# First norm taken from token rows, last gate moved into the expert rows, last gathers in one run

### Which function is being tuned?

```python
silu_c = jax.nn.silu(c)
for layer in range(DEPTH):
    mod_l = jnp.split((silu_c @ w_mod[layer] + b_mod[layer])[:, None, :], 6, axis=-1)
    a_lat = _rmsnorm(h_lat, g_mix[layer]) * (1 + mod_l[1]) + mod_l[0]
    p_lat = jnp.split(a_lat @ w_in[layer], SPLIT_AT, axis=-1)
    ...
    h_lat = h_lat + mod_l[2] * (jnp.concatenate([o[1] for o in outs], axis=-1) @ w_out[layer])
    f_lat = (_rmsnorm(h_lat, g_ffn[layer]) * (1 + mod_l[4]) + mod_l[3]).reshape(-1, d_model)
    y_lat = _hier_moe(f_lat, *moe_p)        # two experts per token, rows weighted and summed
    h_lat = h_lat + mod_l[5] * y_lat.reshape(bsz, n_lat, d_model)
return h_lat
```

### What was edited?

At the start, ScalarE takes each token's sum of squares from the token rows as they arrive (`accum_out`), six columns instead of 768 are rooted and inverted, a diagonal matrix per tile is multiplied by ones on TensorE to spread the roots over partitions, and DVE multiplies hT by them out of PSUM. The column sums over squares are gone from layer 0. The scale and shift of the even chunks is applied by ScalarE, of the odd ones by DVE. The transposes wait for pairs of tiles, not for all six.

At the end, layer 1's gate is spread into a row form (16 small matmuls, two ScalarE copies) while the routing is worked out, DVE multiplies it in as it takes the expert outputs out of PSUM (which ScalarE did), hT is transposed to token rows into all eight PSUM banks right behind the experts, all eight gathers are issued with no wait between them, and two DVE operations per tile give the output rows, which are stored.

```diff
@@ sync
             for t in range(NT):
...
-                sp.dma_start(ar(A_B + t * D, D), src).then_inc(S("x_in"), 16)
+                sp.dma_start(ar(A_B + t * D, D), src).then_inc(S(f"x_in{t // 2}"), 16)
@@ tensor
-            pe.wait_ge(S("x_in"), 16 * NT)
-
+            pe.wait_ge(S("tables_in"), 32)
             for t in range(NT):
+                pe.wait_ge(S(f"x_in{t // 2}"), 32)
...
+            def token_roots():
+
+                pe.wait_ge(S("rs_diag"), 1)
+                pe.wait_ge(S("tok_a"), NT)
+                pe.wait_ge(S("tok_d"), NT)
+                for bk, (a, b) in enumerate(segs(0)):
+                    last = pe.matmul(PS[:, 2 + bk, 0:b - a], ones, rs[:, a:b], start=True, stop=True)
+                last.then_inc(S("rs_ps"), 1)
...
+                if L == LAYERS - 1:
+                    pe.wait_ge(S("ftok_a"), OT0[L] + T)
+                    for c in range(DC):
+                        g = mod4[:, L, 40 + c, 0:1]
+                        pe.matmul(PS[:, c // 4, (c % 4) * P:(c % 4 + 1) * P], bc(g, (0, P)), ident, start=True, stop=True,
+                                  skip_group_check=True)
+                        q = c // 2
+                        last = pe.matmul(PS[32 * q:32 * q + 32, 2, (c % 2) * P:(c % 2 + 1) * P], bc(g, (0, 32)), ident,
+                                         start=True, stop=True, skip_group_check=True)
+                    last.then_inc(S("ftok_ps"), 1)
...
                 if L == 0:
-                    for i in range(MOD_NORM - 1):
+                    for i in range(MOD_NORM):
                         mod_job(i)
                         if i:
                             mod_columns(i - 1)
-                norm_sums(L)
-                if L == 0:
-                    mod_columns(MOD_NORM - 2)
-                    mod_job(MOD_NORM - 1)
+                        else:
+                            token_roots()
                     mod_columns(MOD_NORM - 1)
+                else:
+                    norm_sums(L)
...
-                combine(L)
-            pe.wait_ge(S("h_final"), LAYERS)
+                if L == 0:
+                    combine(L)
             for i, t in enumerate(out_tiles(1)):
-                if i >= 2:
-                    pe.wait_ge(S("tok_a"), NT + i - 1)
-                    pe.wait_ge(S("tok_d"), NT + i - 1)
                 for c in range(DC):
-                    last = pe.transpose(PS[:, 2 * (i % 2) + c // 4, (c % 4) * P:(c % 4 + 1) * P],
-                                        hT[:, c, t * P:(t + 1) * P], ident)
+                    last = pe.transpose(PS[:, 2 * i + c // 4, (c % 4) * P:(c % 4 + 1) * P], hT[:, c, t * P:(t + 1) * P], ident)
                 last.then_inc(S("tok_ps"), 1)
@@ scalar
+            def tokens_in():
+                for t in range(NT):
+                    act.wait_ge(S(f"x_in{t // 2}"), 32)
+                    act.activation(ar(A_RAW, D), ar(A_B + t * D, D), ACT.Square, accum_out=ss[:, t:t + 1]).then_inc(S("sq_x"), 1)
+                    act.wait_ge(S("tok_ps"), t + 1)
+                    act.activation(hT[:, 0:4, t * P:(t + 1) * P], PS[:, 2 * (t % 2), :].rearrange("p (c n) -> p c n", c=4),
+                                   ACT.Copy).then_inc(S("tok_a"), 1)
+                    act.wait_ge(S("sq_x"), t + 1)
+                act.wait_ge(S("var_done"), 1)
+                act.activation(ss[:, 0:NT], ss[:, 0:NT], ACT.Sqrt).then_inc(S("sqrt_done"), 1)
+                act.wait_ge(S("acol_ready"), 1)
+                for c in range(0, DC, 2):
+                    act.wait_ge(S("nrm_x"), c + 1)
+                    for s, a, b in streams(0, N):
+                        last = act.activation(aT[:, c, a:b], aT[:, c, a:b], ACT.Identity,
+                                              scale=acol4[:, 0, 0, c, s:s + 1], bias=mod4[:, 0, c, s:s + 1])
+                    last.then_inc(S("aT_ready"), 1)
@@ vector
+            def token_norm():
+
+                s6 = ss[:, 0:NT]
+                dve.wait_ge(S("sq_x"), NT)
+                dve.tensor_scalar(s6, s6, 1.0 / D, EPS, mul, ALU.add).then_inc(S("var_done"), 1)
...
+                dve.wait_ge(S("sqrt_done"), 1)
+                link(dve.reciprocal(s6, s6))
+                dve.tensor_tensor(rs.rearrange("p (t n) -> p t n", t=NT), bc(ident, (0, NT), (1, P)), bc(s6, (1, NT), (0, P)), mul
+                                  ).then_inc(S("rs_diag"), 1)
+                mod_evac(0)
+                dve.wait_ge(S("rs_ps"), 1)
+                dve.wait_ge(S("tok_a"), NT)
+                for c in range(DC):
+                    dve.tensor_tensor(aT[:, c, :], hT[:, c, :], PS[:, 2:4, :].rearrange("p b n -> p (b n)")[:, 0:N], mul
+                                      ).then_inc(S("nrm_x"), 1)
+                for i in range(1, MOD_NORM):
+                    mod_evac(i)
+                    mod_sum(i - 1)
+                mod_sum(MOD_NORM - 1)
+                mod_scale(0, 0, 4 * MOD_NORM, [0])
+                dve.wait_ge(S("acol_ready"), 1)
+                for c in range(1, DC, 2):
+                    for s, a, b in streams(0, N):
+                        last = dve.tensor_scalar(aT[:, c, a:b], aT[:, c, a:b], acol4[:, 0, 0, c, s:s + 1], mod4[:, 0, c, s:s + 1],
+                                                 mul, ALU.add)
+                    last.then_inc(S("aT_d"), 1)
...
+                def y_gated(g):
+                    k, sub = SUBS[L][g]
+                    dve.wait_ge(S("dn_ps"), g0 + g + 1)
+                    if sub == 0:
+                        dve.wait_ge(S(f"y_out{k % 2}"), 16 + 16 * stores(L, k))
+                    dve.tensor_tensor(ysb(k % 2)[:, sub * 256:(sub + 1) * 256], PS[:, 5 + g % 2, 0:256], gate_sub, mul
+                                      ).then_inc(S("y_a"), 1)
...
+                    else:
+                        dve.tensor_tensor(ysb(par)[:, 0:512], PS[:, 5, :], gate_row[:, 0:512], mul)
+                        dve.tensor_tensor(ysb(par)[:, 512:], PS[:, 6, :], gate_row[:, 512:], mul).then_inc(S("t_dve"), 1)
...
             for i, t in enumerate(out_tiles(1)):
                 dve.wait_ge(S("tok_ps"), NT + i + 1)
...
-                dve.tensor_copy(restok[:, i % 2, 512:], PS[:, 2 * (i % 2) + 1, :]).then_inc(S("tok_d"), 1)
+                dve.wait_ge(S(f"g_in{i}"), 32 * (NT // 2 * (i < 2) + 1))
+                o = restok[:, i, :]
+                link(dve.scalar_tensor_tensor(out=o, in0=y_pair(i, 1), scalar=wtok[:, NT + t:NT + t + 1],
+                                              in1=PS[:, 2 * i:2 * i + 2, :].rearrange("p b n -> p (b n)"), op0=mul, op1=ALU.add))
+                dve.scalar_tensor_tensor(out=o, in0=y_pair(i, 0), scalar=wtok[:, t:t + 1], in1=o, op0=mul, op1=ALU.add
+                                         ).then_inc(S("tok_d"), 1)
@@ gpsimd
-                    if i >= 2:
-                        pool.wait_ge(S("hup"), OT0[L] + i - 1)
+                    if L == 0 and i >= 2:
+                        pool.wait_ge(S("hup"), i - 1)
                     for k in range(TOPK):
                         pool.indirect_dma_start(
-                            out=r12(i, k), out_offset=None, in_=dram["y_rows"],
+                            out=y_pair(i, k) if L else r12(i, k), out_offset=None, in_=dram["y_rows"],
...
-                        ).then_inc(S(f"g_in{i % 2}"), 16)
+                        ).then_inc(S(f"g_in{i if L else i % 2}"), 16)
```

More of the change, by code:

```diff
@@ L313, in sq_base, with nrm_base @@
         def sq_base(L, w):
+            return (DC + STEPS) * L + DC * (w - 1)
+        def nrm_base(L, w):
             return (DC + STEPS) * L + DC * w
@@ L638, in r12, with y_pair @@
             return ar(A_F + 4 * D + (2 * (i % 2) + k) * D, D)
-        restok = ftok
+        restok = ar(A_F, 4 * D).rearrange("p (b n) -> p b n", b=4)
+        gate_sub = ar(M_X + 4 * D + 14 * P, 2 * P)
+        gate_row = rows[:, 0:D]
+        def y_pair(i, k):
+            return ar(M_GU[1] + (2 * i + k) * D, D)
         def win_loads(L, j):
@@ L667, in _ @@
         def _(sp):
-            sp.dma_start(K[:, :], io["consts"]).then_inc(S("consts_in"), 16)
-            sp.dma_start(cols[:, :], io["cols"]).then_inc(S("cols_in"), 16)
+            sp.dma_start(K[:, :], io["consts"]).then_inc(S("tables_in"), 16)
+            sp.dma_start(cols[:, :], io["cols"]).then_inc(S("tables_in"), 16)
             for t in range(NT):
                 src = io["ctx"][0, t * P:(t + 1) * P, :] if t < CT else io["x"][0, (t - CT) * P:(t - CT + 1) * P, :]
-                sp.dma_start(ar(A_B + t * D, D), src).then_inc(S("x_in"), 16)
+                sp.dma_start(ar(A_B + t * D, D), src).then_inc(S(f"x_in{t // 2}"), 16)
             def mod_load(i):
@@ L834, in _ @@
             for i in range(NT - CT):
-                sp.wait_ge(S("tok_a"), NT + i + 1)
                 sp.wait_ge(S("tok_d"), NT + i + 1)
-                sp.dma_start(out[0, i * P:(i + 1) * P, :], restok[:, i % 2, :]).then_inc(S(f"f_out{i % 2}"), 16)
```

(104 more changed lines are left out.)

### Where does the old version spend its time?

The page is one execution under the profiler, slowest core; times in us unless marked ns, Lnnn a source line. Parts: engine busy times, 40 slices in busy tenths (PEclk is TensorE's granted clock), DMA queues, the critical chain, the costliest instruction groups (busy, mean ns, idle before and its releaser), DMA issues.

```text
span 2080.7 us, 36365 instructions
## 1 busy us (share of the span) xinstructions
PE 1833.0 (88%) x15671; PEld 1153.4 (55%) x15671; DVE 794.7 (38%) x1692; ACT 583.0 (28%) x1232; POOL 84.8 (4%) x74
## 2 busy tenths in 40 slices
PE   5999999889899879999995699999799886999773
PEld 3454658666545645555542355468466764555432
DVE  2433457578821521111103442356678233111003
ACT  2213223467611311111110313233577231111100
POOL 0000000100100000000001000000100000000001
PEclk9899999999999879999997799999899997999986
DMA  9541101290252677799986112101000438999953
GB/s 365 200 142 53 31 1 51 73 293 20 81 202 87 260 244 285 258 314 348 385 321 243 42 34 94 31 1 51 21 2 12 153 108 277 368 386 380 388 211 131
DMA packets 198591, 361.38 MB, mean 174 GB/s; under 512 B 12216, under 2 KB 74176, under 8 KB 198176
## 3 DMA queue, kind: packets, MB, share of 16 engines
q1 hardware_dynamic: 175696, 316.31, 42.9%
q0 software_dynamic: 6736, 23.99, 3.6%
q10 hardware_dynamic: 16000, 18.75, 2.5%
HBM read 318.26 MB, written 40.77 MB: 173 GB/s over the span
## 4 chain that ended last, share of the span: by engine, by line
PE 75%; DVE 11%; DMA 5%; ACT 5%; SPq 3%; issue 2%; POOL 0%; ACTq 0%; POOLq 0%; DVEq 0%
PE ps L916 14%; PE ps L1284 14%; PE ps L1307 7%; PE ps L1184 7%; PE ps L901 6%; PE ps L1026 4%; PE ps L1060 3%; PE ps L1085 2%; PE ps L866 2%; PE ps L1344 2%; ACT arena L1628 1%; PE ps L1265 1%; SPq L792 1%; DMA arena<-in_moe_w_up 1%; PE ps L885 1%
## 5 line engine op out<-in xcount | busy, mean ns | idle before, releaser
L1284 PE MATMUL ps<-arena 128*32 128x256 f32 x6080 | 352.9, 385 | 13.2 <-DMA arena<-in_moe_w_up 11.8
L916 PE MATMUL ps<-arena 128*128 128x256 f32 (+2 forms) x1056 | 349.1, 486 | 0.9 <-ACT arena L1502 0.9
L1284 PEld LDWEIGHTS ps<-arena 128*32 128x32 f32 x6080 | 203.1, 112 | 146.4 <-issue 20.5
L916 PEld LDWEIGHTS ps<-arena 128*128 128x128 f32 x1056 | 199.0, 191 | 130.5 <-issue 116.4
L2383 DVE TENSOR_TENSOR arena<-ps,arena 128x128 f32<-128x128 f32 x95 | 27.7, 291 | 495.3 <-ACT arena L1722 495.3
L1307 PE MATMUL ps<-arena 128*32 128x256 f32 x3040 | 183.3, 382 | 1.7 <-DVE arena L2389 1.5
L1184 PE MATMUL ps<-arena 128*128 128x256 f32 (+1 forms) x512 | 143.4, 434 | 2.0 <-DVE arena L2075 2.0
L901 PE MATMUL ps<-arena 128*128 128x256 f32 (+1 forms) x384 | 130.8, 501 | 11.8 <-ACT arena L1441 11.6
L1026 PE MATMUL ps<-arena 32*128 32x256 f32 (+5 forms) x528 | 132.9, 513 | 8.9 <-ACT arena L1628 4.9
L1628 ACT ACTIVATE arena<-ps,att_small 128x768 f32<-128x768 f32 (+2 forms) x160 | 123.1, 772 | 19.7 <-DVE att_small L1994 16.5
L1307 PEld LDWEIGHTS ps<-arena 128*32 128x32 f32 x3040 | 89.9, 110 | 62.3 <-DVE arena L2389 1.8
(11 more groups left out here) (342 smaller groups left out, 2039.1 us busy)
## 6 DMA issues: line engine op xcount, KB each, us to landing
arena<-in_moe_w_gate SPq DMA_DIRECT2D x32, 2048.0 KB
arena<-in_moe_w_up SPq DMA_DIRECT2D x32, 2048.0 KB
arena<-in_moe_w_down SPq DMA_DIRECT2D x32, 2048.0 KB, 13.5
arena<-in_w_mod SPq DMA_DIRECT2D x24, 2048.0 KB, 17.8
y_rows<-zeros_t SPq DMA_DIRECT2D x2, 9216.0 KB
arena<-in_w_in SPq DMA_DIRECT2D x6, 2048.0 KB, 7.9
arena<-in_w_in SPq DMA_DIRECT2D x8, 1024.0 KB, 5.7
y_rows<-arena ACTq DMA_DIRECT2D x76, 96.0 KB
```

The lines of the kernel that those rows point to most:

```text
L916: last = pe.matmul(PS[:, 4 + k % 2, 0:ch[2]], aT[:, c, t * P:(t + 1) * P], wbuf[:, j % 2, c, 0:ch[2]], start=(c == 0), stop=(c == DC - 1))
L1284: last = pe.matmul(PS[32 * q:32 * q + 32, 2 + g % 2, 0:2 * P], xT(k % 2)[:, a:a + SUB], gate_up_cols(r, c, q), start=(c == 0), stop=(c == ...
```

### How long did it take before?

| | before |
|---|---|
| median of 3 runs | 2084.05 us (2080.42 to 2088.05) |
| profiled execution | 2082.55 us, span 2080.7 us |
| busy share PE / DVE / ACT / POOL | 88% / 38% / 28% / 4% |
| first matmul of the input projection | at 57.78 us |
| last indirect store of expert rows done, gathers start | at about 2036 us |
| PE idle before the matmuls that make the slot list, layer 1 (L1241) | 12.6 us, waiting for DVE |

### What was expected?

Between its ends the kernel was taken as bound by TensorE and the expert weight stream; 17 us at the start plus 21 at the end, less about 2 for friction, made 36 us saved: 2048 us, range 2038 to 2062.

### Faster or slower?

New time over old: 0.9839, so faster.

The changed kernel takes 2054.36 us (median of 4 runs), the kernel before 2084.6 us (median of 4 runs beside it; 2084.26 us over 11 runs beside the experiments). The ratio is 0.9839, with a 95% interval of 0.9817 to 0.9861: 33.6 us less, or 2051 us. By the ratio that is 3 us above the predicted 2048 us, by the median 6 us, and both are inside the predicted range. One of the four runs (2087.25 us), and two of the six of the kernel with the start alone (2104.87 and 2109.83 us), were disturbed and are not in the ratios.

A forecast was written before the change was run, and what follows sets the result against it.

The forecast's parts named there:

- The end: From the last gathers to the span's end: the kernel's end falls at about 2059.5 us, 21 us less.
- the first sum: At the end: gathers start at 2036 us, eight at 1.25 us each, last rows landed by 2053.5 us.
- The start: Before the input projection: roots are ready before the weights, w_in lands at 42.5 us; 17 us saved in all.
- The other path: Before the input projection: fourth w_mod block lands at 36 us; its job, copy, transposes and first affine end at about 42.
- the 2.2 us of waiting that the split was to save: At the input projection: its 2.2 us wait for ScalarE's affine goes when two engines share the affine.
- 15.3 us: At the input projection: beginning with the data at 42.5 us instead of 57.8 removes 15.3 us.
- the 2 us for friction: Whole kernel: about 2 us taken off the summed savings of 17 and 21 us.
- the costs: Layer 1: the gate's row form hides in the routing, DVE can take gated outputs, the tail block pays 0.7 us more.
- The strongest rival: Layer 1's experts: DVE's gated outputs hold TensorE and start savings are lost, giving 2087 us; any slower outcome had 0.02.
- The two gated halves of the tail block: Tail block after the experts: costs 0.7 us more because DVE now takes both halves.
- The gate's 16 matmuls: Layer 1's routing: the gate's row form hides in the 12.6 us that TensorE idles there.

### Why was the prediction right, and where it was off?

**The main cause.** TensorE and the stream of weights are busy through the whole middle of the kernel, so the change could only win where TensorE stood still for a chain of small steps, and it did: with the new end alone the kernel took 2064.84 us instead of 2084.26 (ratio 0.9907, 0.9888 to 0.9926), with the new start alone the ratio was 0.9942 (0.9922 to 0.9962), and their product 0.9849 is the 0.9839 of the whole change within the intervals.

**The end was right in mechanism and size.** The prediction let the last gathered rows arrive 17.5 us after the gathers could start, and the span end 6 us later. Measured were 17.4 us (2030.21 to 2047.60) and 5.7 us. That the first sum came out so close is partly luck. It counted eight steps of 1.25 us to the last issue, where there are seven (8.7 us measured), and let the last rows land 7.4 us after their issue, where they took 8.6 us; the two errors cancel. The name of the change points to the eight gathers in a run, but that is the small part: with the third and fourth pair held back until earlier tiles were done, the end took 26.2 us instead of 23.1, so the run brings 3 us on top of the rest. The other 18.5 us of the 21.6 come from what no longer stands behind the gathers: a transpose of 1.97 us and a gating of 2.16 us in every tile, 5.95 us of transposes back at the very end, and copies. The gate became a factor in an operation that takes the expert output out of PSUM anyway, and the residual's transposes (3.71 us) run while the last store is under way.

In the Trainium skill, "DMA: Bandwidth & Descriptors", section "SWDGE vs HWDGE vs iDMA", GpSimd builds the descriptors of its own DMAs in software. The traces agree in so far as a gather keeps POOL busy for 0.94 us and the next follows 1.24 us after it, so eight need 10 us however early their data are there.

**The start was right: transfers set it, on two paths at once.** The prediction took the landing of w_in (21.4 + 21.1 us) as the new start of the projection, 42.5 us. It began at 42.82 us, 15.0 us earlier than before, and its first weight load waited for that transfer. The other path, which the prediction put at about 42 us, ended at the same time: the fourth w_mod block was there at 37.1 us, and its job and the first affine were done at 42.6. With the affine on ScalarE alone w_in landed already at 41.7 us, and the projection still began at 43.47, behind this second path, whose job ran at the slow clock. So w_in alone is not the floor. The long steps that were removed are the column sums (10.5 us of matmuls) and the reciprocal: 4.95 us for 768 columns before, 0.19 us for six after. The Trainium skill, "VectorE: DVE Perf Modes", section "First, the fixed hardware budget", says that DVE does a reciprocal as an iterated division with a repeat count of 8. The trace agrees that it is slow per element: 4.95 us, where a multiplication of the same 128x768 took 0.95 us.

**Wrong: the 2.2 us of waiting that the split was to save.** The prediction took the idle time before the first matmul of the projection, 2.15 us waiting for ScalarE, and added it to the 15.3 us by which the projection begins earlier. Those 15.3 us already hold it, since the wait lies before the first matmul: it was counted twice. Nor does the split shorten it. It is a wait for the first chunk, which needs one affine whoever does the others: 2.16 us after the change, and 2.16 us with the affine on ScalarE alone. That the start still gave 18 us where 17 were predicted is luck: the first 32 matmuls became 2.95 us shorter (13.51 to 10.56 us), which the prediction did not have. This comes from the pace after the first chunk. ScalarE alone hands over a chunk every 1.2 us, and with it alone the matmuls took 12.86 us, the last chunks waiting for it; with both engines they took 10.56 us at full clock in one execution and 12.10 us at clock 0.87 in another. So the split brings 0.8 to 2.3 us, and the more the better the clock is. In the total it does not show: with the affine on ScalarE alone one execution took 2052.37 us, within the 2047.04 to 2055.17 us of the changed kernel.

**Too small: the 2 us for friction.** The gains at the ends are 39.5 us in the profiled pair, and by the ratio 33.6 us are left, so some 6 us are lost where 2 were allowed; in the profiled pair itself it was 12. Saved time did not reach the end in full. Part of this looks systematic. In all four kernels with the new start, ScalarE waited 5.0 to 5.5 us for the last store of expert rows of layer 0, and 3.6 us in the two with the old start; the experts of layer 0 took 326.2 to 326.9 us in the four kernels with the new start, and 325.0 and 325.2 us in the two with the old one. Another part is the granted clock: the 16 matmuls ahead of that store took 7.13 us at clock 1.00 before and 8.78 us at 0.81 in the whole change, and the attention of layer 1 took 247.9 us before and 251.5 after, with 33 and 37 us at the slow level, but 248.6 us in another execution with the same start and the same gate. With the start alone the time fell by 12 us (8 to 16), though the projection's later matmuls stood 16 to 18 us earlier, and with the end alone by 19.4 where the end itself was 22.2 us shorter. What makes the store slower was not found.

**Right: the costs did not show.** DVE took the gated outputs of layer 1's experts without holding TensorE: that stretch is 273.1 us before and after. The strongest rival, 0.6 us of TensorE's time lost in each of some 40 sub-blocks, did not happen. The two gated halves of the tail block, which DVE now takes alone, cost 0.6 us, where the prediction had 0.7: from the last matmul to the issue of the store it is 1.5 us instead of 0.9. The gate's 16 matmuls only just fitted into the wait for the routing: they ran from 1714.1 to 1724.5 us, 10.3 us at the slow clock, and DVE's input for the slot list was ready at 1724.1, so 0.4 us were lost.

### To carry to other kernels

At the tail of a kernel, move everything that does not need the last transfer's data ahead of it, and fold linear factors into an operation that passes over the data anyway; that was 18.5 of 21.6 us here, and issuing the transfers in one run was 3. At the head, take the landing of the first weights as the floor and shorten the compute chain only down to it. An idle time in front of the first item of a stream is a latency, and splitting the stream over two engines does not shorten it; the split pays behind the first item, and only where the consumer is faster than one producer. Before two savings are added, see whether the one lies inside the other.

### What did the runs show of the hardware that was not expected?

- The last store of 512 KB of expert rows in layer 1 took 2.7 us from issue in the kernel before and in those with one half of the change alone, and 4.45 to 4.63 us in the three kernels with both, at the same size. No run tells why.
- A block of 16 matmuls of 128x512 took 7.13 us at granted clock 1.00 and 8.78 us at 0.81; 32 matmuls (16 of 128x512, 16 of 128x256) took 10.56 us at 1.00 and 12.10 at 0.87. In stretches with long waits the clock often stood at its lower level (1.2 GHz): all of the 12.5 us from the slot list to the first expert in layer 0, in which TensorE was busy for 6.9 us, and 21.5 of the last 23.1 us of the changed kernel, in which TensorE did nothing.
